# The high halves of 60 weight slabs fetched rounded from HBM instead of copied by ScalarE, and GpSimd's products moved to VectorE

## The edit

For slabs 5 to 64 (`CAST_FROM` to before the first branch slab) GpSimd issues a second transfer of the same slab from HBM, of float32 into the rounded type of `w_hi`; ScalarE no longer copies them. GpSimd computes only six low halves of branch slabs and its share of `w_out`; the products of i, xc and the forget gates are VectorE's. The product by `valid` goes: instead the decay a is zeroed in the column where a core's first own sequence block begins (`keep`), so that the state from the padding is dropped. Small transfers (gate weights, the other half of the keys, the rows of forget sums) are issued by SyncE between slab loads, or by ScalarE. The scale of the scores is put into q, so that the negated row maximum comes from one instruction.

```diff
-POOL_LO_START = [3, 4]
-POOL_LO = POOL_LO_START + [FIRST[job] for job in (("wr", 3), ("wr", 5), ("wa", 1), ("wa", 3), ("wa", 5), ("wr", KT - 1))]
+POOL_LO = [FIRST[job] for job in (("wr", 3), ("wr", 5), ("wa", 1), ("wa", 3), ("wa", 5), ("wr", KT - 1))]
+
+CAST_FROM, CAST_TO = 5, FIRST["wr", 0]
+def rounded_by_act(n):
+
+    return n + 1 if n < CAST_FROM else CAST_FROM + n - CAST_TO + 1
...
                 for n in range(3, RING):
                     load(n)
+                    if n == CAST_FROM - 1:
+                        gate_weights(0)
...
+                    for i in range(CT):
+                        if n == LAST["k", i] + RING_LO:
+                            if i:
+                                forget_rows(i)
+                            keys_other_half(i)
+                            if i < CT - 1:
+                                gate_weights(i + 1)
...
+                for n in range(CAST_FROM, CAST_TO):
+                    pool.wait_ge(s_used, n - RING_HI + 1)
+                    pool.dma_start(w_hi[:, n % RING_HI, 0:width(n)], slabs[n][:, 0:width(n)]).then_inc(w_hi_in[n % RING_HI], 16)
...
-                    pool.wait_ge(s_i, i + 1)
-                    nc.gpsimd.tensor_tensor(i_t[:, :], i_t[:, :], xc[:, :], ALU.mult).then_inc(s_ix, 1)
-                    pool.wait_ge(s_ix, 2 * i + 1)
-                    nc.gpsimd.tensor_tensor(i_t[:, :], i_t[:, :], valid_b[:, :], ALU.mult).then_inc(s_ix, 1)
...
                     while done[0] <= min(n, RING - 1):
                         m = done[0]
+                        done[0] += 1
+                        if CAST_FROM <= m < CAST_TO:
+                            continue
                         act.wait_ge(w_in_sem[m % RING_LO], 16 * (m // RING_LO + 1))
...
-                            dve.wait_ge(s_whi, m + 1)
+                            if CAST_FROM <= m < CAST_TO:
+                                dve.wait_ge(w_in_sem[m % RING_LO], 16 * (m // RING_LO + 1))
+                                dve.wait_ge(w_hi_in[m % RING_HI], 16 * (m // RING_HI))
+                            else:
+                                dve.wait_ge(s_whi, rounded_by_act(m))
...
+                def gated_input(i):
+
+                    dve.wait_ge(s_i, i + 1)
+                    nc.vector.tensor_tensor(i_t[:, :], i_t[:, :], xc[:, :], ALU.mult).then_inc(s_ix, 1)
...
+                    nc.vector.tensor_tensor(a_heads, a_heads, keep[:, :], ALU.mult).then_inc(s_rg, 1)
...
-                    nc.vector.tensor_reduce(mx[:, u:u + 1], ps_s[:, :], AX.X, ALU.max).then_inc(s_max, 1)
-                    dve.wait_ge(s_max, u + 1)
-                    nc.vector.tensor_scalar(ngm[:, u:u + 1], mx[:, u:u + 1], -SCALE, None, ALU.mult).then_inc(s_neg, 1)
+                    nc.vector.tensor_reduce(ngm[:, u:u + 1], ps_s[:, :], AX.X, ALU.max, negate=True).then_inc(s_neg, 1)
...
                 last_u_lo(gate_a, gate_a_f, ua_hi, 3)
+                gated_input(CT - 1)
                 scan_input(CT - 1)
                 recurrence(CT - 1)
```

More of the change, by code:

```diff
@@ L109, with build @@
 GATES_INSIDE = [i for i in FILL2 if FILL2[i][0] == "v"]
-def build(nc, x, valid, pad_mask, prm_d, pre_w, bf_d, b_merge, post_w, gate_w, slabs, out):
+def build(nc, x, valid, keep_d, pad_mask, prm_d, pre_w, bf_d, b_merge, post_w, gate_w, slabs, out):
     f32, f32r, bf16 = mybir.dt.float32, mybir.dt.float32r, mybir.dt.bfloat16
@@ L164, in build @@
         st8 = sb("st8", [P, 4, TT + 1])
-        mx = sb("mx", [P, HEADS])
         ngm = sb("ngm", [P, HEADS])
@@ L169, in build @@
         bf = sb("bf", [HEADS, 2])
+        keep = sb("keep", [P, TT])
         r_t = xpad[:, PAD:]
         a_t = xc_hi_f[:, :]
+        a_heads = xc_hi_f[:, :].rearrange("p (m c) -> p m c", c=P)[:, :, 0]
         s_t = xc_lo_f[:, :]
@@ L197, in build @@
         w_in_sem = [sem(f"slab_in_{n}") for n in range(RING_LO)]
+        w_hi_in = [sem(f"slab_hi_in_{n}") for n in range(RING_HI)]
         s_whi, s_wlo, s_wlo_pool, s_used = sem("w_hi_ready"), sem("w_lo_ready"), sem("w_lo_pool_ready"), sem("slab_used")
@@ L200, in build @@
         s_prm, s_bf_in = sem("params_in"), sem("forget_bias_in")
-        s_validb, s_mb_in = sem("valid_bf16"), sem("merge_bias_in")
+        s_validb, s_keep, s_padm, s_mb_in = sem("valid_bf16"), sem("keep_in"), sem("pad_mask_stored"), sem("merge_bias_in")
         s_x = [sem(f"x_in_{t}") for t in range(TT)]
@@ L206, in build @@
         s_pro, s_sp = sem("softplus_step"), sem("softplus_act")
-        s_logf, s_ftok, s_f, s_fact, s_fdve, s_chi, s_clo, s_c_out = (sem(n) for n in (
-            "log_f", "f_tokens", "f_turned", "f_act", "f_dve", "c_hi", "c_lo", "c_stored"))
+        s_ftok, s_f, s_fact, s_fdve, s_chi, s_clo, s_c_out = (sem(n) for n in (
+            "f_tokens", "f_turned", "f_act", "f_dve", "c_hi", "c_lo", "c_stored"))
         s_staged, s_turned, s_biased, s_qhi, s_qlo = (sem(n) for n in (
@@ L219, in build @@
             "k_hi", "k_lo", "k_dup", "c_rows_0_in", "c_rows_in", "q_one"))
-        s_s, s_max, s_neg, s_exp, s_rinv, s_norm = (sem(n) for n in (
-            "scores", "row_max", "neg_max", "exp_done", "row_sum_inv", "probs_ready"))
+        s_s, s_neg, s_exp, s_rinv, s_norm = (sem(n) for n in (
+            "scores", "neg_max", "exp_done", "row_sum_inv", "probs_ready"))
         s_pt, s_phi, s_plo, s_pv, s_half, s_osum, s_o, s_ua = (sem(n) for n in (
@@ L294, in _, with gate_weights, keys_other_half, forget_rows @@
                             load(n)
+                def gate_weights(i):
+                    if i:
+                        sy.wait_ge(s_gwlo, i)
+                    else:
+                        sy.wait_ge(s_zero, 5)
+                    for b in range(2):
+                        rows = slice(b * HD, (b + 1) * HD)
+                        sy.dma_start(gw_raw[rows, :, rows], gate_w[i, rows, :, :]).then_inc(s_gw, 16)
+                def keys_other_half(i):
+                    sy.wait_ge(s_khi, 2 * i + 2)
+                    sy.dma_start(k_hi[HD:P, 0, :].bitcast(f32), k_hi[0:HD, 0, :].bitcast(f32)).then_inc(s_kdup, 16)
+                    sy.dma_start(k_hi[0:HD, 1, :].bitcast(f32), k_hi[HD:P, 1, :].bitcast(f32)).then_inc(s_kdup, 16)
+                def forget_rows(i):
+                    sy.wait_ge(s_s, 2 * i)
+                    for h in range(2):
+                        r0 = HD * (1 - h)
+                        sy.dma_start(k_lo[r0:r0 + 3, h, :].bitcast(f32), c_d[:, 2 * i + h, :]).then_inc(s_crow, 16)
                 for n in range(3, RING):
                     load(n)
+                    if n == CAST_FROM - 1:
+                        gate_weights(0)
                     if n in W_OUT_AFTER:
@@ L325, in _ @@
                 pool.wait_ge(s_zero, 5)
[L326 to L348, removed]
+                pool.dma_start(c_d[2], pad_mask.to_broadcast([HEADS, SEQ])).then_inc(s_padm, 16)
                 pool.dma_start(valid_b[:, :], valid.to_broadcast([P, SEQ])).then_inc(s_validb, 16)
+                pool.dma_start(keep[:, :], keep_d.to_broadcast([P, TT])).then_inc(s_keep, 16)
                 pool.wait_ge(s_xn, TT)
@@ L354, in _, with slab_lo @@
                     pool.dma_start(merge[:, s, :], b_merge[s:s + 1, :].to_broadcast([P, D])).then_inc(s_mb_in, 16)
[L355 to L375, removed]
-                    pool.wait_ge(s_i, i + 1)
-                    nc.gpsimd.tensor_tensor(i_t[:, :], i_t[:, :], xc[:, :], ALU.mult).then_inc(s_ix, 1)
-                    pool.wait_ge(s_ix, 2 * i + 1)
-                    nc.gpsimd.tensor_tensor(i_t[:, :], i_t[:, :], valid_b[:, :], ALU.mult).then_inc(s_ix, 1)
-                for m in POOL_LO[len(POOL_LO_START):]:
+                for n in range(CAST_FROM, CAST_TO):
+                    pool.wait_ge(s_used, n - RING_HI + 1)
+                    pool.dma_start(w_hi[:, n % RING_HI, 0:width(n)], slabs[n][:, 0:width(n)]).then_inc(w_hi_in[n % RING_HI], 16)
+                def slab_lo(m):
+                    cols = slice(0, width(m))
+                    pool.wait_ge(s_whi, rounded_by_act(m))
+                    nc.gpsimd.tensor_tensor(w_lo[:, m % RING_LO, cols], w_lo_f[:, m % RING_LO, cols],
+                                            w_hi[:, m % RING_HI, cols].bitcast(f32), ALU.subtract).then_inc(s_wlo_pool, 1)
+                for m in POOL_LO:
                     slab_lo(m)
@@ L398, in hi_until @@
                         nc.scalar.activation(w_hi[:, m % RING_HI, 0:width(m)], w_lo_f[:, m % RING_LO, 0:width(m)], ACT.Copy).then_inc(s_whi, 1)
-                        done[0] += 1
                 def after(job, ahead=RING_HI):
@@ L416, in split_q @@
                         rows = slice(h * HD, (h + 1) * HD)
-                        nc.scalar.activation(q4[rows, :, h, :], four(stage[rows, :]), ACT.Copy).then_inc(s_qhi, 1)
+                        nc.scalar.activation(q4[rows, :, h, :], four(stage[rows, :]), ACT.Copy, scale=SCALE).then_inc(s_qhi, 1)
                 def silu(c):
@@ L497, in split_c @@
                 def split_c():
```

(52 more changed lines are left out.)

## What the kernel has to compute

```python
h = rms_norm(x, pre_norm_w)
z = h @ w_in + b_in          # q k v f_logit gate_a x_r gate_r mg_a mg_r, 1024 columns each (f_logit 16)
c = cumsum(log_sigmoid(f_logit))
s = q_t . k_s / sqrt(64) + c_t - c_s          # for s <= t, else masked
y_a = (softmax(s) @ v) * silu(gate_a) @ w_branch_a

xc = conv_b + sum_j conv_w[j] * x_r[t - 3 + j]
r, i = sigmoid(block_diag(xc, rg_wa) + rg_ba), sigmoid(block_diag(xc, rg_wx) + rg_bx)
a = exp(-8 * r * softplus(-lam))
h_t = a_t * h_{t-1} + sqrt(1 - a_t**2) * (i_t * xc_t)
y_r = (h * silu(gate_r)) @ w_branch_r

m = sigmoid(mg_a) * y_a + sigmoid(mg_r) * y_r
out = x + rms_norm(m @ w_out, post_norm_w)
```

## Where the time went without the edit

| | |
|---|---|
| time, median of 3 runs | 516.58 us (515.44 to 517.35) |
| profiled execution, slowest core | span 527.0 us (cores 504.2 to 527.0) |
| TensorE busy (matmuls) | 478.3 us, 91% |
| VectorE busy | 350.8 us, 67% |
| ScalarE busy | 303.5 us, 58% |
| GpSimd busy | 103.2 us, 20% |
| DMA | 58.87 MB, mean 112 GB/s |

### One profiled run, no edit

The page is one execution under the profiler, slowest core; times in us unless marked ns, Lnnn a source line. Parts: engine busy times, 40 slices in busy tenths (PEclk is TensorE's granted clock), DMA queues, the critical chain, the costliest instruction groups (busy, mean ns, idle before and its releaser), DMA issues. The chain is left out here.

```text
span 527.0 us, 6351 instructions; the slowest of 8 cores (504.2 to 527.0 us)
## 1 busy us (share of the span) xinstructions
PE 478.3 (91%) x2460; PEld 404.7 (77%) x2460; DVE 350.8 (67%) x428; ACT 303.5 (58%) x377; POOL 103.2 (20%) x91
## 2 busy tenths in 40 slices
PE   4899999979989999999799999998999999699265
PEld 2799887768867899888588998876899988477144
DVE  4676567829753982558759824873994556888982
ACT  5464536943859396238576661557495438768331
POOL 1024020420004002100040040002201201533630
PEclk9988888878878899999899999999999999989659
DMA  7903318841281120211911202176111212988101
GB/s 219 313 1 113 115 40 247 222 107 42 68 285 53 43 81 1 85 43 61 306 40 41 80 6 81 42 164 236 48 41 40 86 40 71 315 266 305 45 37 41
DMA packets 17468, 58.87 MB, mean 112 GB/s; under 512 B 2749, under 2 KB 2749, under 8 KB 17438
## 3 DMA queue, kind: packets, MB, share of 16 engines
q1 hardware_dynamic: 14482, 51.98, 30.4%
q0 software_dynamic: 2800, 6.40, 4.8%
q10 hardware_dynamic: 156, 0.08, 0.1%
HBM read 53.87 MB, written 0.72 MB: 104 GB/s over the span
## 5 line engine op out<-in xcount | busy, mean ns | idle before, releaser
L748 DVE TENSOR_TENSOR w_lo<-w_lo_f,w_hi 128x1024 fp32r<-128x1024 f32 (+2 forms) x73 | 91.5, 1269 | 33.9 <-ACT w_hi L398 33.4
L398 ACT ACTIVATE w_hi<-w_lo_f 128x1024 fp32r<-128x1024 f32 (+2 forms) x81 | 82.4, 1046 | 28.6 <-DMA w_lo_f<-in_slabs 24.9
L1209 PE MATMUL ps_x<-w_lo,h_hi 128*128 128x256 f32 x192 | 54.3, 283 | 0.0
L1210 PE MATMUL ps_x<-w_hi,h_lo 128*128 128x256 f32 x192 | 54.3, 283 | 0.0
L1208 PE MATMUL ps_x<-w_hi,h_hi 128*128 128x256 f32 x192 | 54.3, 283 | 0.0
L933 DVE TENSOR_REDUCE mx<-ps_s 128x1 f32<-128x1024 f32 x16 | 19.5, 1218 | 39.7 <-PE ps_s L1237 39.5
L1145 PE MATMUL ps_a<-h_hi,w_hi 128*128 128x512 f32 x128 | 42.7, 417 | 1.3 <-DVE w_lo L748 1.3
L1145 PE MATMUL ps_b<-h_hi,w_hi 128*128 128x512 f32 x128 | 42.4, 413 | 0.0
L1145 PE MATMUL ps_a<-h_lo,w_hi 128*128 128x512 f32 x128 | 41.4, 406 | 0.0
L1145 PE MATMUL ps_a<-h_hi,w_lo 128*128 128x512 f32 x128 | 41.4, 406 | 0.0
L1145 PE MATMUL ps_b<-h_lo,w_hi 128*128 128x512 f32 x128 | 41.2, 404 | 0.0
(11 more groups left out here) (256 smaller groups left out, 1128.0 us busy)
## 6 DMA issues: line engine op xcount, KB each, us to landing
w_lo_f<-in_slabs SPq DMA_DIRECT2D x78, 512.0 KB, 5.3
k_hi<-k_hi POOLq DMA_DIRECT2D x16, 256.0 KB, 6.8
h_lo_f<-in_slabs SPq DMA_DIRECT2D x4, 1024.0 KB, 8.1
xc<-in_x SPq DMA_DIRECT2D x2, 512.0 KB, 5.6
p_t_f<-in_x SPq DMA_DIRECT2D x2, 512.0 KB, 14.0
merge<-in_b_merge POOLq DMA_DIRECT2D x2, 512.0 KB, 5.5
w_lo_f<-in_slabs SPq DMA_DIRECT2D x2, 408.0 KB, 8.0
xpad<-in_x SPq DMA_DIRECT2D x1, 512.0 KB, 4.3
```

Source lines behind the costliest of these rows:

```text
L398: nc.scalar.activation(w_hi[:, m % RING_HI, 0:width(m)], w_lo_f[:, m % RING_LO, 0:width(m)], ACT.Copy).then_inc(s_whi, 1)
L748: nc.vector.tensor_tensor(w_lo[:, m % RING_LO, 0:width(m)], w_lo_f[:, m % RING_LO, 0:width(m)], w_hi[:, m % RING_HI, 0:width(m)].bitcast(f ...
L1209: mm(dst, h_hi[:, kt, tok], wlo[:, cols], start=False, stop=False)
L1210: last = mm(dst, h_lo[:, kt, tok], whi[:, cols], start=False, stop=(kt == KT - 1))
```

## Expected

TensorE was taken to bound the kernel, busy 478.3 of 527.0 us. Transfer stalls of 11 to 17 us, less about 9 of waits, plus about 1.3 at the end, gave +3 to +9 us; predicted 520 us, range 507 to 540.

## Measured

New time over old: 1.076, so slower.

The changed kernel takes 556.36 us (median of 4 runs, 555.63 to 557.96) against 516.29 before (515.44 to 517.35): 1.076 times as long, with an interval of 1.072 to 1.081. That is 40 us slower, and beyond the range of the forecast. In some executions, whatever the kernel, several cores are granted a lower clock than the others for a long stretch and take longer; where a number suffers from it, the clock is given beside it.

A forecast was written before the change was run, and what follows sets the result against it.

The forecast's parts named there:

- The direction and the main mechanism: Whole kernel: slower, chance 0.50, because 60 further reads of 512 KB, 31 MB, fall where slabs are used up fastest.
- The forecast's own sum: Whole kernel: transfer stalls less today's waits, plus a longer end, together +3 to +9 us.
- the estimate of 11 to 17 us of transfer stalls: Runs of 8 to 12 chunk slabs: second reads arrive late and stall TensorE 11 to 17 us in all.
- a run of 8 slabs as 2 to 3 us: Each of three runs of 8 chunk slabs: an estimated 2 to 3 us of transfer stalls.
- that of 12 as 5 to 8: First run of 12: 27 to 30 us of transfer against about 22 us of TensorE's work, 5 to 8 us of stalls.
- How much the ring slots ahead hide: Runs of chunk slabs: five ring slots ahead hide the slab transfers only in part in a run of 8.
- 275 to 312 GB/s for full queues: Chunk slab runs: full queues move about 275 to 312 GB/s, so both halves of a slab take 3.4 to 3.8 us.
- The 9 us of old waits: Kernel body: about 9 us of TensorE's waits before the change were subtracted from the transfer stalls.
- The ceiling of the gain: Kernel body: relieving ScalarE and GpSimd can give at most the 11 us that TensorE idled.
- The end: Last recurrence: the wait of 10.27 us becomes about 1.3 us longer, since the product moves onto VectorE.
- the forecast's "a little": VectorE, no longer slowed by products on GpSimd, takes a little off the sum; no size given.
- The opposite case: Whole kernel: transfers arrive in time, rounding costs no rate, most of the 11 us vanish: 508 us; faster had chance 0.34.

## Looking back

### Why the prediction was wrong

The forecast was 520 us with a range of 507 to 540, for a kernel that fetches 60 slabs a second time, rounded, instead of having ScalarE copy them. The time was 556.4. The direction and the main mechanism were right; the stalls were sized at half to two thirds of what they are on core 2, waits were subtracted that were not given back, and two terms were missing. The forecast's own sum, 3 to 9 us on 516.6, gives 520 to 526 us, of which it took the lower end.

**The main cause: the second reads meet queues that were nearly full.** With ScalarE's copies put back and nothing else undone the kernel took 528.8 us, so 27.6 of the 40 us belong to the 31 MB of second reads. With the same bytes brought unrounded and rounded by ScalarE afterwards it took 558.8 us, so it is the reading and not the rounding. With 54% of the bytes in as many transfers an execution with an even clock took 539.6 us, 10.8 over the 528.8 and so 39% of those 27.6, so it is the amount and not the number of transfers. Where it falls is shown by the runs of chunk slabs, the stretches in which 12 or 8 slabs in a row are used up by six matmuls each: on core 2 the four of them took 72.7 us before, 103.3 with the second reads and 78.7 with ScalarE's copies put back. A run of 8 slabs, fetched twice, is 8.4 MB, or 25 us at the 327 to 339 GB/s measured in them, and these runs took 22.0 to 24.7 us: they last about as long as their transfers.

**The step that failed first is the estimate of 11 to 17 us of transfer stalls, less 9 of the old waits.** It took a run of 8 slabs as 2 to 3 us and that of 12 as 5 to 8. On core 2, against the kernel with ScalarE's copies put back, the runs of 8 grew by 3.6, 6.2 and 6.9 us and that of 12 by 7.9: 24.6 us in all. So the run of 12 was sized rightly, and the three runs of 8, 16.7 us together against 6 to 9, at about half. Two things went wrong:
- How much the ring slots ahead hide was put in without a working. The rate was not the fault: 275 to 312 GB/s for full queues, read from windows of 25 us, is near the 327 to 339 measured. But those windows were wider than the runs, and the share of 0.57 at 178 GB/s in the one at tile 1 hides how full the queues were: cut to the run, the same trace shows 0.89 at 280 GB/s there, and 0.92 at 299 and 0.93 at 293 in tiles 3 and 5. In tile 3, 299 GB/s over 15.4 us are 4.6 MB and 339 over 22.0 are 7.5 MB. Of the 4.2 MB of eight second transfers 2.9 were thus moved within the run, the rest outside it; these 2.9 MB take 8.4 us at 339 GB/s, and the run grew by 6.6 over the kernel before. The slots ahead moved a part out of the run, and hid little of what stayed in it.
- The 9 us of old waits weren't given back. On core 2 TensorE idled only 7.2 us in the four runs before, and 28.7 after. The waits for low halves grew, as each low half now needs two landings: in the chunk matmuls into `ps_x` they went from 3.8 to 21.1 us on that core.

**The ceiling of the gain was not put to the test.** The forecast held that the body could give at most 11 us, since TensorE idled no more than that and relief for ScalarE and GpSimd counts only through it. In the runs of chunk slabs ScalarE's busy time fell from 56.3 to 34.4 us on core 2, and the runs grew by 30.6 us; nothing there contradicts the ceiling, and no run here reaches for it.

**The clock was left out.** In the stalled runs the granted clock's mean was 0.79 to 0.92, where it had been 1.00, and TensorE's busy time in them rose from 65.5 to 74.7 us for the same matmuls: 9.2 of the 30.6 us. In the timeline of core 2 after, behind waits of 2.21 and 3.63 us, matmuls follow each other at 0.43 us instead of 0.23, the lower of the two levels (1.2 and 2.4 GHz):
```profile
83.70 0.39 PE L1186 MATMUL ps_a<-w_hi,h_lo 128*128 128x512 f32 x1
83.93 0.39 PE L1184 MATMUL ps_a<-w_hi,h_hi 128*128 128x512 f32 x1
...
86.98 0.80 PE L1184 MATMUL ps_a<-w_hi,h_hi 128*128 128x512 f32 x1 [2.21 <-DVE w_lo L760]
...
88.00 0.63 PE L1186 MATMUL ps_a<-w_hi,h_lo 128*128 128x512 f32 x1
88.43 0.63 PE L1184 MATMUL ps_a<-w_hi,h_hi 128*128 128x512 f32 x1
```
TensorE's mean clock over the span of core 2 was 0.972 before and 0.948 after. So a stall costs more than its length.

**Two terms were missing, 12.8 us together.** Both are changes of order that look like housekeeping in the diff. The small transfers were moved into SyncE's queue between slab loads: their waits hold up the loads behind them, 6.2 us without one just when the 12-slab run starts. That gap is followed in the trace to a wait of 5.9 us of ScalarE for a slab and of 3.7 us of TensorE for ScalarE. With the small transfers put back on GpSimd (ScalarE's copies and the low halves of slabs 3 and 4 being back already) the kernel went from 525.1 to 517.5 us. And the low halves of slabs 3 and 4 went from an idle GpSimd to VectorE, where they stand behind the first values; TensorE waited 3.5 us and then ran at the low clock. With these low halves alone put back beside ScalarE's copies it went from 528.8 to 525.1 us, a step whose intervals overlap, but whose wait is gone from the trace. With both put back nothing is left of the difference: 1.000 of the time before. (The two steps, 7.6 and 3.7 us, make 11.3 of the 12.8 us; the kernel before took 516.0 us beside the first of these kernels and 517.2 beside the later two.)

**The end was right.** The product moved onto VectorE was to lengthen the last wait of 10.3 us by 1.3; it is 11.6 us. Taking products from GpSimd helped by more than the forecast's "a little": at the first branch slabs, where GpSimd no longer multiplies, VectorE's low halves take 1.2 us instead of 2.6, and that stretch went from 11.1 to 7.4 us on core 2. With both missing terms undone it takes 7.2 us, the last wait is still 11.6, and the run of 12 slabs takes 25.7 us against 22.3 before; that such gains and losses add up to nothing is measured as a whole (1.000) and not part by part.

**The opposite case** needed three things: transfers in time, rounding without cost, and the old waits gone. The second held as far as the two kernels with and without rounding in the transfer show it (556.4 and 558.8 us); the other two didn't.

What limits the reads, the 16 queues of a core or the memory behind them, isn't settled. The four runs on core 2 moved 327 to 339 GB/s; in the window of its first run the other seven moved 272 to 307. The Trainium skill (DMA: Bandwidth & Descriptors, Specifications) gives about 358 GB/s as the share of HBM per core, and these runs stay below it; but in the first branch slabs core 2 moved 412 GB/s over 7.4 us. The Trainium skill (HBM Reference, Specifications (TRN2)) says that a core streaming alone goes well above the share. The trace agrees in so far as six of the other seven cores, each counted from its own start, moved only 76 to 162 GB/s in that stretch (the seventh 327). Core 2 and, for one of the six, core 3:
```profile
468.50:475.90 7.40, 6.27 (x25) 4.61 (x26) 7.07 (x8) 6.52 (x8) 3.61 (x2) 1.00 1.02 412
...
468.50:475.90 7.40, 7.40 (x40) 6.24 (x39) 1.90 (x4) 6.12 (x8) 0.00 (x0) 1.00 0.53 156
```
Which core shares memory with core 2, and how far the cores' starts lie apart, isn't shown. That transfers issued by different engines run on the same 16 DMA engines, as the Trainium skill states (DMA: Bandwidth & Descriptors, Issuing engines are not separate DMA queues), agrees with the landing of SyncE's raw slabs, which went from 5.3 to 10.2 us once GpSimd issued beside it. A longer ring, or second reads placed before the runs, wasn't tried.

### What to carry to other kernels

Before fetching something twice to relieve an engine, cut the trace at the stretch where the data is used up fastest, not at round times, and read the DMA share there, however low the mean over the span is. Here it was about 0.9: what the second reads added within the run of tile 3, 2.9 MB, is worth 8.4 us at the rate of the queues, and the run grew by 6.6. Ask how long the run would take at the full rate of the queues; where that is more than TensorE needs for it, the run grows towards that length (here 25 us by this working, and 22.0 to 24.7 measured), and TensorE's clock falls in it. Then ask whether the relieved engine ended any of TensorE's waits; here ScalarE was 21.9 us less busy in the runs, and they got no shorter. And treat each transfer that moves to another issuing queue as a change of its own: an in-order queue that waits for a producer holds up every load behind it.

### What the runs showed of the hardware

At the end of this kernel VectorE and GpSimd stop each other for whole instructions. In the kernel after, core 2, VectorE:
```profile
498.80 3.39 DVE L937 SCALAR_TENSOR_TENSOR xc_lo_f<-xc_hi_f,xc_lo_f 128x1024 f32<-128x1024 f32 x1
502.23 4.35 DVE L943 TENSOR_TENSOR xc_hi_f<-xc_hi_f,keep 128x8 f32<-128x8 f32 x1
506.49 1.21 DVE L945 TENSOR_TENSOR xc_lo_f<-xc_lo_f,i_t 128x1024 f32<-128x1024 f32 x1
507.74 2.29 DVE L947 TENSOR_TENSOR_SCAN xpad<-xc_hi_f,xc_lo_f 128x1024 f32<-128x1024 f32 x1
```
and GpSimd in the same stretch:
```profile
498.67 2.44 POOL L378 TENSOR_TENSOR w_lo<-w_lo_f,w_hi 128x1024 fp32r<-128x1024 f32 x1 [4.52 <-ACT w_hi L402]
501.06 5.48 POOL L386 TENSOR_TENSOR h_lo<-h_lo_f,h_hi 128x2048 fp32r<-128x2048 f32 x1
512.58 4.52 POOL L386 TENSOR_TENSOR h_lo<-h_lo_f,h_hi 128x2048 fp32r<-128x2048 f32 x1 [6.03 <-ACT h_hi L701]
```
A product of 8 columns took 4.35 us and ended as GpSimd's instruction ended, at 506.5 us; the operation before it took 3.39 us, and ended 1.1 us after GpSimd's at 501.1. GpSimd's instruction of 5.48 us, which begins there, takes 4.52 when it stands later on. In the kernel before it was the scan that stood there: 6.47 us, against 2.29 here:
```profile
469.83 6.47 DVE L923 TENSOR_TENSOR_SCAN xpad<-xc_hi_f,xc_lo_f 128x1024 f32<-128x1024 f32 x1
```
The Trainium skill (SBUF — State Buffer, SBUF: two separate sides) describes a port pair that the two hold by turns, each for its whole instruction; the trace agrees. By these rows a part of the wait of 10 to 12 us at the end is owed to GpSimd's low halves of `w_out`; moving them away wasn't tried.
